# Two modulation items weighed and summed on VectorE, and three waits of TensorE filled with products

## What was changed

ON_VECTOR gains items 8 and 9: their products on TensorE and the copies of their rows on ScalarE go, their weighing goes onto VectorE, in the order shown, and the reductions over partitions of items 9 and 10 stand behind the products of "glu". A helper issues products of the identity with itself, whose results nobody reads: 12 ahead of the first `outputs`, 10 ahead of the output projection and 8 ahead of the gather of the second layer's expert stage.

```diff
@@ -358,7 +358,7 @@
 
 
         SS_BANK = [6, 4, 0, 4, 0]
-        ON_VECTOR = (10, 11, 18, 19, 20, 21)
+        ON_VECTOR = (8, 9, 10, 11, 18, 19, 20, 21)
         LATE_BANK = {20: 5, 21: 5, 22: 1, 23: 5}
         GATHER_ORDER = (0, 2, 3, 4, 6, 7, 1, 5)
         ROW_BANKS = (4, 6)
@@ -768,9 +768,7 @@
             eng.activation(va[:, 1, :], bank[7], ACT.Gelu_apprx_tanh).then_inc(uvb_act, 1)
             gelu_y(0)
             gelu_y(1)
-            copy_row(8)
             gelu_y(2)
-            copy_row(9)
             eng.wait_ge(vvar_ready, 1)
             eng.activation(vstat, vstat, ACT.Sqrt).then_inc(vstd_ready, 1)
             gelu_y(3)
@@ -1210,13 +1208,16 @@
             take_columns(6)
             states(2)
             take_columns(7)
+            weigh(8, 0, 2)
             states(3)
             norm_v()
+            weigh(8, 2)
+            weigh(9)
+            gating()
+            weigh(10)
             take_columns(8)
-            weigh(10)
             take_columns(9)
             make_gain(1).then_inc(mod_ready, 1)
-            gating()
             take_columns(10)
             weigh(11, 0, 6)
 
@@ -1606,6 +1607,11 @@
                                      start=True, stop=True, skip_group_check=True)
                 ins.then_inc(rows_of_rstd, 1)
 
+            def keep_going(b, n):
+
+                for i in range(n):
+                    eng.matmul(bank[b][:, 0:P], ident, ident, start=True, stop=True, skip_group_check=True)
+
             def token_turn(start, end):
 
                 eng.wait_ge(x_updated, KD * 2 + end)
@@ -1727,6 +1733,8 @@
             def outputs(q):
 
                 y = bank[4 + q % 2]
+                if q == 0:
+                    keep_going(4, 12)
                 eng.wait_ge(taps_ready, QUADS)
                 if q >= 2:
                     eng.wait_ge(gelu_ready, q - 1)
@@ -1805,14 +1813,10 @@
             ada(7)
             v_tile(1)
             ada_turn(7)
-            ada(8)
             eng.wait_ge(uvb_ready, 6)
             eng.sem_inc(slot_used[SLOT["v"]], 1)
             outputs(2)
-            ada_turn(8)
-            ada(9)
             outputs(3)
-            ada_turn(9)
             eng.wait_ge(late_s, 16)
             eng.wait_ge(v_ready, 1)
             for g in range(HEADS_A):
@@ -1822,7 +1826,7 @@
                                      start=True, stop=True)
                 if g % 2:
                     ins.then_inc(s_ready, 1)
-            ada_columns(10)
+            ada_columns(8)
 
             eng.wait_ge(gelu_ready, QUADS)
             w = item("glu", 4)
@@ -1832,6 +1836,8 @@
                                      ab[:, 4 + k, :], start=k == 0, stop=k == 3)
                 if m % 2:
                     ins.then_inc(glu_ready, 1)
+            ada_columns(9)
+            ada_columns(10)
             eng.wait_ge(glu_ready, 2)
             eng.sem_inc(slot_used[SLOT["glu"]], 1)
 
@@ -1860,6 +1866,7 @@
             def out_weights(j):
                 return ring[:, SLOT["out", j], :].rearrange("p (k n) -> p k n", k=KD)
 
+            keep_going(4, 10)
             eng.wait_ge(s_used, 1)
             eng.wait_ge(ab_ready, 2)
             project_item(("out", 0), ((out_weights(0), ab_tiles),), OUT_BANKS[0:2], 4, lambda pair: None if pair else ada_columns(11))
@@ -2134,6 +2141,7 @@
                     if i == TT - 1:
                         ins.then_inc(hg_mm, 1)
 
+                keep_going(0, 8)
                 for k in range(0, KD, 2):
                     for i in range(TT):
                         gather(0, GATHER_ORDER[k], i)
```

## The program it belongs to

```python
c_act = silu(c)                                  # (1, 1024)
for layer in range(2):
    mod = c_act @ ada_w[layer] + ada_b[layer]    # (1, 6 * 1024)
    sh_m, sc_m, g_m, sh_f, sc_f, g_f = split(mod, 6)
    h = modulate(rmsnorm(x, norm_mix_g[layer]), sh_m, sc_m)
    y = ab_mixer(h, ...) if layer == 0 else mla_mixer(h, ...)
    x = x + g_m * y
    h = modulate(rmsnorm(x, norm_ffn_g[layer]), sh_f, sc_f)
    y = swiglu(h, ...) if layer == 0 else moe_swiglu(h, ...)
    x = x + g_f * y
# ab_mixer: gelu(h @ w_in) split in u, v and b; u * (w_s @ rmsnorm(v) + b_s) (gating);
# b through a two-way scan (states, outputs), gelu, times sigmoid(y @ w_glu); both @ w_out
```

## Where the time went without the edit

| | value |
|---|---|
| median of 3 runs | 1406.54 us (1404.93 to 1408.13) |
| profiled execution, its own time | 1406.05 us |
| its span | 1404.0 us |
| TensorE busy (products) | 1303.9 us, 93% |
| VectorE busy | 475.4 us, 34% |
| ScalarE busy | 334.9 us, 24% |
| HBM over the span | 332 GB/s |

### Its profile

One profiled execution on the slowest core, in us unless ns is written; L12 is line 12 of the kernel. 1 busy time (PEld: TensorE's weight loads), 2 busy tenths in 40 slices (PEclk: granted clock), 3 DMA queues, 4 the chain that ended last, 5 costly groups with the idle time before them and its releaser, 6 DMA issues.

```text
span 1404.0 us, 25571 instructions
## 1 busy us (share of the span) xinstructions
PE 1303.9 (93%) x9600; PEld 732.0 (52%) x9601; DVE 475.4 (34%) x892; ACT 334.9 (24%) x578; POOL 93.0 (7%) x131
## 2 busy tenths in 40 slices
PE   5989899999999999989999989998997998899897
PEld 4776789999988697323333322332332332233234
DVE  5996746555566735232111010100110011011015
ACT  4652244333331616110111110110110111011014
POOL 0152000000000004000000000000000000000000
PEclk9989999999999999999999999999999999999999
DMA  9543977443374318999999999999999999999990
GB/s 395 228 177 131 367 305 292 179 180 114 150 317 161 158 61 361 410 430 428 397 428 380 429 430 428 415 429 427 413 429 429 428 415 429 427 414 429 429 409 31
DMA packets 33550, 466.42 MB, mean 332 GB/s; under 512 B 3728, under 2 KB 3856, under 8 KB 4816
## 3 DMA queue, kind: packets, MB, share of 16 engines
q1 hardware_dynamic: 33264, 464.56, 79.6%
q0 software_dynamic: 224, 0.97, 0.2%
HBM read 464.47 MB, written 1.05 MB: 332 GB/s over the span
## 4 chain that ended last, share of the span: by engine, by line
PE 69%; DMA 18%; DVE 5%; issue 1%; ACT 0%; DVEq 0%; SPq 0%; POOL 0%; ACTq 0%
PE psum L2167 23%; DMA ring<-in_moe 18%; PE psum L2232 10%; PE psum L1886 9%; PE psum L1915 5%; PE psum L2181 3%; PE psum L1846 3%; PE psum L1978 2%; PE psum L2225 1%; PE psum L2132 1%; PE psum L2246 1%; PE psum L1952 1%; PE psum L1596 1%; PE psum L1775 1%; PE psum L2063 1%
## 5 line engine op out<-in xcount | busy, mean ns | idle before, releaser
L2167 PE MATMUL psum<-ring 128*64 128x512 f32 x2016 | 449.5, 595 | 32.5 <-DMA ring<-in_moe 26.8
L2167 PEld LDWEIGHTS psum<-ring 128*64 128x64 f32 x2016 | 139.0, 137 | 313.7 <-issue 313.5
L1511 DVE TENSOR_TENSOR arena<-arena,psum 128x256 f32<-128x256 f32 x77 | 32.4, 421 | 498.3 <-ACT arena L917 496.0
L917 ACT ACTIVATE arena<-psum 128x256 f32<-128x256 f32 x77 | 29.6, 384 | 536.9 <-PE psum L2167 424.7
L1517 DVE TENSOR_TENSOR arena<-arena,psum 128x512 f32 x77 | 53.0, 688 | 217.3 <-PE psum L2232 198.5
L1235 DVE TENSOR_TENSOR ring_r<-ring,arena_r 128x1024 fp32r<-128x1024 f32 x72 | 84.1, 1221 | 51.3 <-ACT arena_r L790 51.1
L1886 PE MATMUL psum<-sq_r,arena_r 128*128 128x256 f32 x352 | 98.7, 280 | 1.5 <-PE psum L1915 1.5
L1886 PE MATMUL psum<-sq_r,ring_r 128*128 128x256 f32 x352 | 99.5, 283 | 0.0
L1886 PE MATMUL psum<-h_r,arena_r 128*128 128x256 f32 x352 | 98.8, 281 | 0.0
L562 POOL COPY ring<-arena 128x512 f32 x77 | 46.2, 616 | 753.8 <-PE psum L2167 640.5
L790 ACT ACTIVATE arena_r<-ring 128x1024 fp32r<-128x1024 f32 x72 | 71.2, 1050 | 67.4 <-PE psum L1915 52.4
(11 more groups left out here) (375 smaller groups left out, 1540.0 us busy)
## 6 DMA issues: line engine op xcount, KB each, us to landing
ring<-in_moe SPq DMA_DIRECT2D x168, 2048.0 KB, 19.4
ring<-in_pre SPq DMA_DIRECT2D x48, 2048.0 KB, 11.5
ring<-in_pre SPq DMA_DIRECT2D x5, 1024.0 KB, 6.0
ring<-in_pre SPq DMA_DIRECT2D x1, 1536.0 KB, 11.6
arena<-in_pa SPq DMA_DIRECT2D x1, 1154.0 KB, 5.7
x<-in_x SPq DMA_DIRECT2D x1, 1024.0 KB, 7.7
out<-h SPq DMA_DIRECT2D x4, 256.0 KB, 2.8
ring<-in_pre SPq DMA_DIRECT2D x1, 768.0 KB, 7.3
```

The costliest lines, as they stand in the source:

```text
L917: eng.activation(by_tile(act_e[:, s, :]), up_part(side, s, 0), ACT.Silu).then_inc(e_silu, 1)
L1511: eng.tensor_tensor(by_tile(act_e[:, s, :]), by_tile(act_e[:, s, :]), up_part(side, s, 1), ALU.mult)\
L2167: ins = eng.matmul(bank[UP_BANK[side][s]][64 * j:64 * j + 64, :], hg_now[:, side, s, 4 * h + k, :], w[:, k, j, :], start=h == 0 and k == 0 ...
```

## Measured

Slower: a run takes 2.6% more time than it did.

| | before | changed |
|---|---|---|
| median | 1405.74 us (4 runs) | 1443.48 us (4 runs, 1440.97 to 1445.38) |
| ratio, 95% interval | | 1.026 [1.024, 1.0281] |
| profiled execution, its span | 1406.05, 1404.0 us | 1440.97, 1438.9 us |
| TensorE busy | 1303.9 us | 1305.4 us |
| VectorE busy | 475.4 us | 486.6 us |

The changed kernel is 37.7 us slower. Its profiled execution was the fastest of the four.

The account below looks back on a forecast made before the run. The prediction took the start of the output projection, at 163.55 us, to set the end, with TensorE almost gapless behind it. Kernel before 1406.5 us, plus 35.5 of delay, less 3 for the fills: 1439 us, range 1430 to 1446.

Parts of the forecast that it names:

- The chain: Ahead of the output projection: item 8's columns, glu's load and products, item 9's columns, item 11's load, weighing, gate product; 35.5 us later.
- The end of VectorE's new queue: VectorE, item 7 to weigh(10): added operations, weighing and gating put take_columns(8), which frees slot 0, at 169.5 us.
- Two loads put into the chain: Ring slots 0 and 1: glu's 1 MB takes 5 to 6 us, item 11's load some 8 us; weigh(11) ends at 198.
- The projection starts 35.5 us later and the shift reaches the end: Output projection: starts at 199 us; TensorE runs almost without a gap behind it, so the end shifts too.
- the fills ahead of the projection would give nothing: Ahead of the output projection: no gain from the ten fills, the wait there being far longer than they are.
- the way to a time not slower: Stages behind the projection, transfer engines partly idle, absorb the whole delay; only the fills' 3 us count, 1403.5 us; slower had 0.95.
- Two causes in one sum: Ahead of the projection: VectorE's added weighing and the late release of slots 0 and 1, together 35.5 us.
- The predicted 12.5 us of weighing: VectorE, items 8 and 9: sixteen added operations at 0.78 us each, 12.5 us in all.
- VectorE's time alone: Experiments' rival: 12.5 us of added weighing ahead of the gate product does it all; reordering wins nothing, 1443 us; no chance given.
- The fills give 3 us back: TensorE: about 2 us gained ahead of the first outputs, 1 at the gather, nothing at the projection.

## Looking back

### Why the prediction was right, and where one of its terms was wrong

The change made the kernel 37.7 us slower (1443.48 us against 1405.74), and the main cause is the late release of two ring slots, which bears 18.6 us of it. The time of VectorE's added operations, in their new order, bears 14.3, and the fills 4.1. With modulation items 8 and 9 on VectorE their slots are freed when their columns are taken. Item 8's are taken behind four pieces of VectorE's program (the rest of its own weighing, item 9's, the gating, item 10's), at 169.6 us; only then can the glu weights, which share its slot, be fetched, at 169.8 us where it had been 133.9. TensorE sat idle 19.6 us for them. Item 9's slot is freed behind the glu products, at 184.7 us, and item 11's load, for which VectorE waited 6.9 us, comes behind that, at 184.8 where it had been 141.0. With the same work and only the taking of columns and one reduction moved ahead, the kernel took 1425.8 us, 17.7 less. With TensorE multiplying the two items and freeing the slots as before, and VectorE kept busy with as many operations of the same shapes, it took 1424.9, 18.6 less. (The products of the two items, about 2 us of TensorE each, are back there, so the 18.6 us is the release less what their removal saved.)

The prediction said 1439 us, 1430 to 1446, from a projection 35.5 us later less 3 us for the fills. The chain held; the term of the fills did not. Its terms one by one:

- **The end of VectorE's new queue (predicted: item 8's columns at 169.5 us).** 169.59. The path was right; that the number agrees to 0.1 us is partly luck. The queue began 0.9 us later than put down (item 7's columns at 132.95 and not 132.07), and it was shorter: the sixteen added operations took 11.8 us from start to end and not 12.5. (The terms written down for this point add up to 169.3.)
- **Two loads put into the chain (glu's products at 175, item 9's columns at 185, item 11's weighing done by 198).** 174.99, 184.54, and six of item 11's eight weighings done by 196.99, where the gate product starts. Right, and each of the two transfers was waited for.
- **The projection starts 35.5 us later and the shift reaches the end.** It started 34.8 us later, at 198.39. Two traces of kernels with the same code up to there (before, and with the gather's fill alone) differ by 3.2 us at this start, so an agreement within 1 us is partly luck too. That the fills ahead of the projection would give nothing was right: they were done by 187.7 us, and its first products took 8.97 us against 8.83. About 1 us more was lost at the sums of squares behind its second half (36.0 us late at 223.31), and 1.4 up to the FFN's first products, 1.12 of it at a stop without a wait; the gather stage began 37.5 us late, what follows it 35.1, and the span ended 34.9 us later (1438.9 against 1404.0). So the stages behind took up none of the delay, which had been named as the way to a time not slower. (The medians differ by 37.7 us because the profiled execution was the fastest of its four.)
- **Two causes in one sum.** The prediction added them without saying how much each bears. The runs split it: the kernel before 1406.5, with the three fills 1410.6 (+4.1), with VectorE's added time and its new order 1424.9 (+14.3), with the late release 1443.5 (+18.6). The predicted 12.5 us of weighing belong to the middle step. That VectorE's time alone did it is refuted, and so is that it does nothing. Its new order was not run without the added operations; in the trace of that kernel VectorE waits 1.6 us for item 10's reduction, which the gating had covered before.
- **The fills give 3 us back: this step failed.** Put in alone, all three made the kernel 4.1 us slower (0.27%, interval 0.15% to 0.4%); the twelve ahead of the first outputs alone made it 5.8 us slower. What the twelve were meant to do they did: the clock stayed at 2.4 GHz and TensorE was 2.6 us ahead at 101.55 us. The prediction took that gain as kept. But it then stood still 1.73 us in the middle of the next products with nothing to wait for, the granted clock fell to 0.51, the level of 1.2 GHz, the following 16 products took 8.33 us against 7.09, and at 115.6 us it was 0.9 us behind. In all the traces with this fill TensorE stands at this place, 1.7 to 2.3 us; in the two without it, it does not. How the rest of the 5.8 us arises is not shown: with the twelve alone the glu products took 9.63 us against 7.15, but in the kernel with the gather's fill alone they took 8.84, and its time was unchanged. The fill of the gather gave 2.4 us in the trace where 1 had been put down; its time alone, 0.999 [0.9974, 1.0006], leaves open whether it reaches the end. The fill ahead of the projection wasn't run alone.

The fills' term was 7.1 us off (3 us of gain put down, 4.1 of loss measured). That the whole sum came out only 4.5 us short of the median means that the rest of it was put 2.6 us too high: two misses that partly cancelled.

### What to carry to other kernels

When work moves to another engine, follow the buffers it releases as well as its busy time: here 11.8 us of added operations, in their new order, cost 14, and the release behind them 19 more, although not one load had been touched. Take what frees a buffer as soon as its data is there, and look up who loads into it next. Products that fill idle time move the code behind them and its timing; time them alone, for a gain at the place of the fill can be lost a few microseconds on.

### What the runs showed of the hardware

TensorE's stops without a wait stand at fixed distances in its program. From the stop after 12 of 32 products, which ends at 104.83 us, to the next, after 2 of 64 at 123.72, the changed kernel's rows count 20 + 16 + 32 + 56 + 128 + 2 = 254 products, each with a weight load, and to the one that ends at 140.91 it is 254 again. In the kernel before, the stops that end at 123.50, 137.88, 143.96 and 149.81 us are 254, 127 and 127 products apart. Its last two:

```profile
143.96 2.52 PE L1737 MATMUL psum<-arena 32*32 32x192 f32 x43 [2.14 <-issue]
146.41 2.00 PE L1749 MATMUL psum<-arena,ring 128*32 128x64 f32 x84
149.81 0.86 PE L1749 MATMUL psum<-arena,ring 128*32 128x64 f32 x44 [1.39 <-issue]
```

In the kernel before, the stop that ends at 123.50 is after 26 of the 64: the fills, recorded as 24 products, moved it 24 ahead. Counting 254 back from it, the earlier point falls among the L1775 products of before, from 107.77 us on, where the transfer engines were at 0.02 of their share and no stop shows; in the changed kernel it falls to about 103 us, where they were at 1.05, and TensorE stood for 1.73 us, and 2.0 to 2.2 with only fills added. The Trainium skill, Runtime: NRT & Kernel Launch, section Instruction fetch mechanics, says that an engine's instructions are refilled in blocks of 256 over a DMA queue of its own, at a cost that is mostly hidden. The spacing agrees (127 products with their weight loads are 254 instructions, nearly one such block); the cost wasn't hidden here. That the loads of the ring are what delays the refill is argued from these shares, not tested, and full transfers alone do not make a stop: 127 products ahead of the changed kernel's first one, at about 99.8 us, the share was 1.00 and TensorE ran through.

The length of such a stop changes from run to run. The kernel with only the gather's fill has the same code as the one before up to 530 us, yet its stop in the third block of outputs, after 79 of 128 products, was

```profile
140.62 1.60 PE L1754 MATMUL psum<-arena,ring 128*32 128x64 f32 x49 [2.82 <-issue]
```

and 0.91 us before, and its projection started at 166.72 us against 163.55. So single traces of this kernel can't be compared to better than about 3 us past this point, and changes of a few us need many runs.
